# Gate and cached-value stage of a two-layer decoder step: another order of loads and of TensorE work

## What was changed

The 18 value chunks are spread otherwise: one or two behind each half (tile) of a gate chunk, instead of two or three behind each whole gate chunk, and the last two stand between the halves of gate 7. In the queue each gate chunk behind the first is loaded ahead of the value chunk that would stand just before it. The heads of the second half of the samples are gathered after gate 7's second tile, not between its tiles, and VectorE takes their columns after the split of the first branch chunk. The first branch chunk is used in the order pooled 0, pooled 1, attention 0, attention 1.

```diff
--- before.py
+++ after.py
@@ -107,25 +107,39 @@
     return a.astype(np.float32), m.astype(np.float32), spread.astype(np.float32)
 
 
-V_BEHIND = (2, 3, 3, 3, 3, 2, 2, 0)
+V_BEHIND = ((1, 1), (1, 1), (2, 1), (1, 1), (2, 1), (1, 1), (1, 1), (2, 0))
 
 
 def value_steps():
 
     out, v = [], 0
-    for gate, n in enumerate(V_BEHIND):
-        out.append(("G", gate))
-        out += [("V", v + i) for i in range(n)]
-        v += n
+    for gate, behind in enumerate(V_BEHIND):
+        for x, n in enumerate(behind):
+            out.append(("G", gate, x))
+            out += [("V", v + i, 0) for i in range(n)]
+            v += n
     return out
 
 
 V_STEPS = value_steps()
 
 
+def value_loads():
+
+    out = [(kind, n) for kind, n, x in V_STEPS if x == 0]
+    for gate in range(1, KT):
+        i = out.index(("G", gate))
+        if out[i - 1][0] == "V":
+            out[i - 1], out[i] = out[i], out[i - 1]
+    return out
+
+
+V_LOADS = value_loads()
+
+
 def chunk_kinds():
 
-    steps = ["W" if kind == "G" else "C" for kind, _ in V_STEPS]
+    steps = ["W" if kind == "G" else "C" for kind, _ in V_LOADS]
     return ["W"] * N_IN + ["C"] * (N_CACHE // 2) + steps + ["W"] * (KT + N_DENSE)
 
 
@@ -226,6 +240,13 @@
 def column_job(n):
 
     return ("z", n) if n < 24 else ("zv", n - 24)
+
+
+def branch_tiles(i):
+
+    if i == 0:
+        return [("pb", 0), ("pb", 1), ("ab", 0), ("ab", 1)]
+    return [(name, 2 * i + x) for x in range(2) for name in ("pb", "ab")]
 
 
 def section_attention():
@@ -257,14 +278,14 @@
     for gate in range(KT):
         for x in range(2):
             js.append(((f"g{gate % 2}", gate // 2 * 2 + x), SIX))
-            if (gate, x) == (KT - 1, 0):
+            if (gate, x) == (KT - 1, 1):
                 js.append((("ex", 1), KPOOL))
         if gate == 0:
             js += [(("pt", 1), KPOOL), (("pn", 1), KPOOL)]
         elif gate == EX0_GATE:
             js.append((("ex", 0), KPOOL))
     for i in range(KT // 2):
-        js += [((name, 2 * i + x), None) for x in range(2) for name in ("pb", "ab")]
+        js += [(job, None) for job in branch_tiles(i)]
     js += [(("wo", c), (c,)) for c in range(KT)]
     return js
 
@@ -805,7 +826,7 @@
                 for c in range(C_CACHE, C_CACHE + N_CACHE // 2):
                     send_cache(c)
                 c = C_CACHE + N_CACHE // 2
-                for kind, n in V_STEPS:
+                for kind, n in V_LOADS:
                     if kind == "V":
                         send_cache(c)
                     else:
@@ -1200,32 +1221,32 @@
                         mm(S.ps(job)[32 * b:32 * b + 32], p, tile, False, last, full[S.bank(job)] if last else None, mixed=True)
                         release(n)
 
-                def gates(n):
+                def gates(n, x):
                     w = chunk(L, W_MERGE + n).rearrange("p a (k n) -> p a k n", k=KT)
-                    for x in range(2):
-                        project(S, (f"g{n % 2}", n // 2 * 2 + x), lambda a, k: w[:, a, k, 128 * x:128 * (x + 1)], xn_parts)
-                        if (n, x) == (KT - 1, 0):
-                            gather_heads(1)
-                    done.append(split_used)
-
-                for kind, n in V_STEPS:
+                    project(S, (f"g{n % 2}", n // 2 * 2 + x), lambda a, k: w[:, a, k, 128 * x:128 * (x + 1)], xn_parts)
+                    if x == 1:
+                        done.append(split_used)
+
+                for kind, n, x in V_STEPS:
                     if kind == "V":
                         cache_values(n)
                         continue
-                    gates(n)
-                    if n == 0:
+                    gates(n, x)
+                    if (n, x) == (0, 1):
                         turn_s_probs(1)
-                    elif n == EX0_GATE:
+                    elif (n, x) == (EX0_GATE, 1):
                         gather_heads(0)
+                    elif (n, x) == (KT - 1, 1):
+                        gather_heads(1)
 
                 for i in range(KT // 2):
                     w = chunk(L, W_BRANCH + i).rearrange("p a (b k n) -> p a b k n", b=2, k=4)
-                    for x in range(2):
-                        for b in range(2):
-                            if (i, x) == (0, 0):
-                                e.wait_ge(bl_ready.sem, bl_ready.at(L, b + 1))
-                            project(S, (("pb", "ab")[b], 2 * i + x), lambda a, k: w[:, a, b, k, 128 * x:128 * (x + 1)],
-                                    [branch_split[b][:, a] for a in range(2)], 4)
+                    for name, c in branch_tiles(i):
+                        b, x = ("pb", "ab").index(name), c % 2
+                        if c == 0:
+                            e.wait_ge(bl_ready.sem, bl_ready.at(L, b + 1))
+                        project(S, (name, c), lambda a, k: w[:, a, b, k, 128 * x:128 * (x + 1)],
+                                [branch_split[b][:, a] for a in range(2)], 4)
                     done.append(split_used)
                 for c in range(KT):
                     w = chunk(L, W_OUT + c // 2).rearrange("p a (k n) -> p a k n", k=KT)
@@ -1590,7 +1611,7 @@
                         job = (f"g{n % 2}", n // 2 * 2 + x)
                         S.wait_full(e, job)
                         S.freed(e.activation(gate[2 * job[1] + n % 2], S.ps(job)[:, 0:T], ACT.Sigmoid), job)
-                        if (n, x) == (KT - 1, 0):
+                        if (n, x) == (KT - 1, 1):
                             S.wait_read(e, ("ex", 1))
                             e.activation(branch_split[1][:, 0], attT, ACT.Copy).then_inc(bh_ready.sem, 1)
                     if n == 0:
@@ -1998,9 +2019,9 @@
                 for n in range(KT):
                     if n == EX0_GATE:
                         own_columns(0)
+                    split_low(L, W_MERGE + n + 1)
                     if n == KT - 1:
                         own_columns(1)
-                    split_low(L, W_MERGE + n + 1)
                     if n == 0:
                         new_probs(1)
                     elif n == 3:
```

## What the kernel has to compute

```python
# per layer: x (288 tokens: 256 prompt, 8 x 4 sample), D_MODEL = 1024, heads of 64, three groups of 8 heads
u, q, k, v, gates = project(rmsnorm(x), w_in, ...)     # gates: two of 1024 columns
pool_o = pool_branch(u, ...)
for gi in range(3):                                    # sample: the new keys and values behind the cached ones
    k_all = concatenate([cache[gi][:, :, 0], k]); v_all = concatenate([cache[gi][:, :, 1], v])
    o, l = band_attention_sample(q, k_all, v_all, ...)
att_o = combine_groups(outs, lses)
h = sigmoid(gates[0]) * (pool_o @ w_branch_pool) + sigmoid(gates[1]) * (att_o @ w_branch_attn)
x = x + h @ w_out
x = x + ffn(rmsnorm(x))                                # layer 0: dense SwiGLU, layer 1: top-2-of-8 experts
```

## The kernel as it stood

| | |
|---|---|
| median time of 3 runs | 2013.76 us (2012.53 to 2014.91) |
| span of the profiled execution | 2011.6 us |
| TensorE busy (PE) | 1935.2 us, 96% |
| VectorE busy (DVE) | 616.4 us, 31% |
| ScalarE busy (ACT) | 491.4 us, 24% |
| TensorE idle ahead of the matmuls from xn_split and w_split | 35.9 us, of it 23.6 us ended by VectorE's split (L1759) |
| chain that ended last | PE 90%, DMA 4%, DVE 4%, ACT 2% |
| stage of gates and values | about 272 to 368 us in layer 0, 890 to 984 us in layer 1 |

### One profiled run, no edit

One profiled execution on the slowest core, in us unless ns is written; L12 is line 12 of the kernel. 1 busy time (PEld: TensorE's weight loads), 2 busy tenths in 40 slices (PEclk: granted clock), 3 DMA queues, 4 the chain that ended last, 5 costly groups with the idle time before them and its releaser, 6 DMA issues.

```text
span 2011.6 us, 45346 instructions
## 1 busy us (share of the span) xinstructions
PE 1935.2 (96%) x20758; PEld 1331.4 (66%) x20759; DVE 616.4 (31%) x1036; ACT 491.4 (24%) x756; POOL 163.8 (8%) x236
## 2 busy tenths in 40 slices
PE   6999988999998999998989999999999999999998
PEld 5998866999998998876875353544435353444535
DVE  4455632554445345642442110010101001010111
ACT  3434432344433444532331000000000000000000
POOL 0113100113311112300100000000000000000000
PEclk9999998999999999999999999999999999999999
DMA  7543688745545444479735999999999999999996
GB/s 235 165 138 119 222 276 292 234 144 167 168 168 165 141 142 158 145 259 317 265 131 183 389 389 367 396 379 387 365 395 381 377 397 371 388 370 395 373 384 250
DMA packets 211728, 552.66 MB, mean 275 GB/s; under 512 B 11362, under 2 KB 107658, under 8 KB 195008
## 3 DMA queue, kind: packets, MB, share of 16 engines
q1 hardware_dynamic: 207184, 541.67, 74.2%
q0 software_dynamic: 3072, 8.00, 1.2%
q10 hardware_dynamic: 1280, 0.06, 0.1%
HBM read 542.28 MB, written 7.76 MB: 273 GB/s over the span
## 4 chain that ended last, share of the span: by engine, by line
PE 90%; DMA 4%; DVE 4%; ACT 2%; issue 1%; POOL 0%; DVEq 0%; SPq 0%; ACTq 0%; POOLq 0%
PE psum L903 83%; PE psum L911 7%; DMA low_part<-in_w_in 3%; DVE w_split L1759 2%; ACT w_split L1480 2%; DMA high_part<-in_const_a 0%; DVE high_part L1770 0%; DVE high_part L1766 0%; DVE xn_split L1774 0%; DVE low_part L1752 0%; DVE low_part L2215 0%; DVE low_part L1853 0%; ACT high_part L1457 0%; DVE high_part L1858 0%; ACT high_part L1466 0%
## 5 line engine op out<-in xcount | busy, mean ns | idle before, releaser
L903 PE MATMUL psum<-low_part 128*32 128x512 f32 (+3 forms) x6926 | 676.7, 527 | 6.8 <-ACT low_part L1453 4.7
L903 PE MATMUL psum<-xn_split,w_split 128*128 128x288 f32 x3744 | 528.8, 302 | 35.9 <-DVE w_split L1759 23.6
L903 PEld LDWEIGHTS psum<-xn_split,w_split 128*128 128x128 f32 x3744 | 514.0, 192 | 61.0 <-DVE w_split L1759 33.6
L903 PEld LDWEIGHTS psum<-low_part 128*32 128x32 f32 (+2 forms) x6926 | 241.0, 114 | 398.5 <-issue 390.7
L1759 DVE TENSOR_TENSOR w_split<-low_part,w_split 128x2048 fp32r<-128x2048 f32 x105 | 240.9, 2294 | 369.5 <-ACT w_split L1480 369.3
L903 PE MATMUL psum<-low_part,high_part 128*32 128x256 f32 (+3 forms) x6636 | 346.1, 360 | 3.4 <-DVE low_part L1752 2.3
L903 PEld LDWEIGHTS psum<-low_part,high_part 128*32 128x32 f32 (+1 forms) x6636 | 217.6, 111 | 128.8 <-issue 15.8
L1480 ACT ACTIVATE w_split<-low_part 128x2048 fp32r<-128x2048 f32 x105 | 200.9, 1913 | 364.5 <-PE psum L903 228.6
L911 PE MATMUL psum<-high_part,low_part 128*128 128x128 f32 (+3 forms) x1004 | 131.5, 281 | 13.2 <-DMA high_part<-in_const_a 9.8
L1453 ACT ACTIVATE high_part<-psum 128x384 f32<-128x384 f32 (+2 forms) x72 | 32.4, 498 | 440.4 <-PE psum L911 410.8
L911 PEld LDWEIGHTS psum<-high_part,low_part 128*128 128x128 f32 (+3 forms) x1004 | 111.1, 142 | 34.8 <-issue 19.4
(11 more groups left out here) (151 smaller groups left out, 994.5 us busy)
## 6 DMA issues: line engine op xcount, KB each, us to landing
low_part<-in_we_down SPq DMA_DIRECT2D x112, 1024.0 KB, 7.9
low_part<-in_cache_kv_g SPq DMA_DIRECT2D x72, 1024.0 KB, 5.5
low_part<-in_we_gate SPq DMA_DIRECT2D x64, 1024.0 KB, 8.0
low_part<-in_we_up SPq DMA_DIRECT2D x64, 1024.0 KB, 7.3
low_part<-in_w_in SPq DMA_DIRECT2D x56, 1024.0 KB, 5.2
low_part<-in_we_gate SPq DMA_DIRECT2D x64, 768.0 KB, 7.0
low_part<-in_we_up SPq DMA_DIRECT2D x64, 768.0 KB, 6.6
low_part<-in_w_dense SPq DMA_DIRECT2D x33, 1024.0 KB, 5.2
```

Of the source, the lines that this page charges most:

```text
L903: signal(e.matmul(out, lhsT, rhs, start=start, stop=stop, skip_group_check=mixed), inc)
```

## A guess before measuring

It took TensorE and the loads to bound each other in the stage of gates and cached values. About 6 us per layer, with the gather's 3 us set against 4 us saved, summed to 12 us: 2002 us, range 1994 to 2010.

## On the chip

Change in run time: -1.4%.

The changed kernel took 1985.22 us (median of 4) against 2014.34 us for the kernel before in the same comparison: a ratio of 0.9856, 95% interval 0.9842 to 0.9869, or some 29 us less. One of the four executions ran at a granted clock of 0.75 and took 2462.51 us; the ratio leaves it out, and the median of the other three is 1984.35 us. The profiled execution took 1986.09 us, with a span of 1984.3 us against 2011.6 us, 27.3 us less. The predicted 2002 us and its lower bound of 1994 us were both too high.

A forecast was written before the change was run, and what follows sets the result against it.

The forecast's parts named there:

- What bounds the stage: Gates and cached values: TensorE and loads bound each other; TensorE lacks the next gate chunk's split, ScalarE idling 12.83 us.
- The term that was mis-sized: the loads: Gates and cached values: loads at 0.95 to 1.0 in half the stage; about 6 us per layer back.
- these waits (22 us): TensorE idle time on the gate split: 23.6 us by the page, some 22 us in the two stages.
- The clock: Stages of gates and cached values: the lowered clock costs about 7 us more in layer 0, 5 us in layer 1.
- The gather's wait: End of the stage: VectorE takes the branch split before the second half's head columns, so the gather may wait some 3 us.
- The saving that stood against it: End of the stage: 4 us saved by no longer waiting for gate 7's split.
- The prediction's way to the slower side: Late gather and attention branch's split stall TensorE 5 us per layer, loads gain nothing: 2019 us; chance of slower 0.05.
- The pooled tiles first: First branch chunk: pooled tiles come first and cover most of the chain to the attention branch; no size given.
- That the gain lasts: After the stage: what follows is bound by TensorE, so the gain lasts; sum 12 us.

## Afterwards

### Why the prediction had the direction and the waits right and the size less than half

**The main cause.** TensorE used to stop for gate chunks that landed late and then had to be split for 4.2 us. The kernel took 1985.2 us instead of 2014.3 us because both parts of that wait went at once: gate chunks land ahead of a value chunk, so that their split is covered, and value slots come free after a 3.4 us tile of gate work instead of a 6.6 us chunk, so that the loads pause less. With the loads reordered alone the kernel took 1994.4 us, with the work spread and the loads in the order of use 1995.1 us: 17 us each, where both together gave 29 us. Both parts shorten the same waits, so that the sum is less. Each part is needed with the other in place too: the changed kernel with whole gate chunks and its own order of loads took 2002.4 us, 9 us of the 29.

**What bounds the stage: right.** The prediction named the split of the next gate chunk as what TensorE lacked, and a queue held up by full slots as its reason. In the kernel before ScalarE began to split gate chunk 2 at 293.4 us, in the changed kernel at 284.7 us. The kernel before had four such waits in the stage of layer 0 (timeline of TensorE; the bracket is the idle time and what ended it):

```profile
297.71 8.18 PE L903 MATMUL psum<-xn_split,w_split 128*128 128x288 f32 x48 [3.51 <-DVE w_split L1759]
...
311.43 8.17 PE L903 MATMUL psum<-xn_split,w_split 128*128 128x288 f32 x48 [2.82 <-DVE w_split L1759]
...
340.34 9.17 PE L903 MATMUL psum<-xn_split,w_split 128*128 128x288 f32 x48 [5.02 <-DVE w_split L1759]
...
351.30 6.66 PE L903 MATMUL psum<-xn_split,w_split 128*128 128x288 f32 x48
...
360.87 3.46 PE L903 MATMUL psum<-xn_split,w_split 128*128 128x288 f32 x24 [1.05 <-DVE w_split L1759]
```

In the changed kernel no wait for a split is left in either stage. The Trainium skill, page "Perfetto Trace Analysis", section "Optimization Strategy", says that the same gap repeating on the engine that should be saturated can mean that there is no room for the next tile, by the number of buffers or the size of tiles. The trace agrees: besides the four waits of TensorE, between 270 and 365 us the DMA queue waited 76.6 us for TensorE to free slots. Here an earlier release of the same five slots, with the new order of loads, was enough.

**The term that was mis-sized: the loads.** The prediction held that not all of the idle time would come back, since the loads ran at 0.95 to 1.0 in half of the stage, and counted 6 us per layer by the idle DMA share. The measured stage became 14.3 and 13.6 us shorter. Two things were wrong. Over the whole stage of layer 0 the share had been 0.87 of 95.4 us, which is 12.4 us idle, twice the term; in layer 1 it was 11.2 us. And 0.95 to 1.0 was no ceiling: the changed kernel shows a stretch of 20 us with a share of 1.06 and 375 GB/s, where the stretch read as full (0.99) had moved 325 GB/s. In layer 0 some 10 us of the 14.3 us came out of the idle share, 12.4 us before and 2.4 us after, and the rest out of busier use. The profile before already showed faster loads, in the experts of layer 1 (GB/s in 40 slices of the span, 50 us each):

```profile
GB/s 235 165 138 119 222 276 292 234 144 167 168 168 165 141 142 158 145 259 317 265 131 183 389 389 367 396 379 387 365 395 381 377 397 371 388 370 395 373 384 250
```

In the 20 us from 1600 us the share was 1.00 there, at 399 GB/s. The Trainium skill, page "Perfetto Trace Analysis", section "Roofline", puts the per-core share of the HBM peak at 358 GB/s and the practical ceiling of a single core at about 120% of it. That is some 430 GB/s, an estimate from that page. The trace agrees: 375 and 399 GB/s lie above the first figure and below the second.

**The sum that would have held.** Taken from TensorE's side, the stage can fall to its work at full clock. In layer 0 the waits for splits were 12.4 us. The gate chunks behind the three longest of them took 8.18, 8.17 and 9.17 us instead of 6.67 us, another 5.5 us. The change adds work: a whole gate chunk took 6.60 us from start to start and two halves take 2 x 3.39 us, and a value chunk alone takes 0.99 us against 0.91 us in a group of three, some 2.3 us per layer. The prediction put this work at nothing. A spell of lower clock in the changed kernel costs 1.6 us. That is 12.4 + 5.5 - 2.3 - 1.6 = 14.0 us, and the stage gave 14.3 us. Layer 1 had 10.9 us of waits (1.6 us of them for a copy out of PSUM, TensorE's result memory) and 4.5 us of clock: 13.1 us by the same sum, 13.6 us measured. The prediction had these waits (22 us) and the clock (7 and 5 us, somewhat too much) in hand, but capped their return by the loads.

**The clock.** That it would come back with the waits was right. The granted clock of the stage rose from 0.93 to 0.98 in layer 0 and from 0.94 to 1.00 in layer 1. In the slow gate chunk that starts at 297.71 us it was 0.50, the level of 1.2 GHz, from 298.7 us on, and 1.00, the level of 2.4 GHz, from 301.7 us on. The Trainium skill, page "TensorE: Matmul & The Clock Gate", section "What's actually happening", says that the clock follows how busy TensorE has been, and has just the two levels of 1.2 and 2.4 GHz. The trace agrees for the six waits of 2.41 to 5.02 us in the two stages, each with a gate chunk of 8.17 to 9.17 us behind it instead of 6.67 us. It shows besides a fall with no wait ahead of it, in layer 0 of the changed kernel (last section); that one cost 1.6 us, and its cause stays open.

**The gather's wait: the step did not come true.** The prediction set 3 us of waiting at the late gather of the heads against 4 us saved at gate 7, as VectorE now splits the first branch chunk ahead of the head columns. In the changed kernel TensorE doesn't wait there, because that chunk's split began at 347.9 us instead of 359.6 us; in layer 0 the columns were done 0.7 us before the gather. The risk is real, though: with the work spread and the loads in the order of use TensorE waited 1.4 and 1.7 us there, and with whole gate chunks 3.5 and 4.1 us. The saving that stood against it was too high as well: the wait at gate 7 had been 1.05 us in layer 0, 0.27 us in layer 1, and not 4 us. The prediction's way to the slower side, 5 us of such stalls in each layer and nothing gained, would make 2024 us by its own terms and not 2019 us.

**The pooled tiles first: right and small.** With the old order of the first branch chunk TensorE waited 1.22 us in each layer for the split of the attention branch. In the changed kernel there is no such wait.

**That the gain lasts: right.** The two stages became 27.9 us shorter in the profiled execution and the span 27.3 us.

What stays open: a ring of more than five slots was not tried, the new numbers of value chunks were not taken back with the loads in the order of use, and the moves of the gather and of the head columns were not undone by themselves.

### What to carry to other kernels

When one in-order queue feeds a consumer that needs preparation and one that does not, put the load that needs the preparation one place ahead, so that the chunk landing last is the cheap one; here a gate chunk cost its landing and 4.2 us, a value chunk only its landing. Release ring slots in small, even steps, and price it: the half chunks cost 2.3 us of TensorE work per layer, and with the new order of loads they removed 18 us of waits and low clock in layer 0. To size such a change, take the share of idle loads and TensorE's work at full clock over the whole stage, not over the stretches that look full.

### What the runs showed of the hardware

A DMA share of 0.95 to 1.0 in this profile is no limit: with the same chunks the share reached 1.06 and 375 GB/s over 20 us. Equal shares can stand for unequal rates: 0.99 went with 325 GB/s in the stage before, 1.00 with 399 GB/s in the experts of layer 1.

TensorE's clock can fall with no idle time in the profile. In layer 0 of the changed kernel TensorE was busy in every stretch, and yet the granted clock dropped where the first value chunks of the second half begin, whose group holds matmuls over 32 rows (timeline of TensorE, then the stretch from 320 to 324 us, with a clock of 0.69):

```profile
315.94 6.13 PE L924 MATMUL psum<-low_part 32*128 32x512 f32 x22
322.00 3.66 PE L924 MATMUL psum<-xn_split,w_split 128*128 128x288 f32 x24
```

```profile
320.00:324.00 4.00, 4.00 (x25) 2.22 (x18) 1.83 (x1) 0.00 (x0) 0.00 (x0) 0.69 0.36 103
```

The same group in layer 1 took 4.69 us at full clock:

```profile
919.61 4.69 PE L924 MATMUL psum<-low_part 32*128 32x512 f32 x22
924.23 3.46 PE L924 MATMUL psum<-xn_split,w_split 128*128 128x288 f32 x24
```

It cost 1.6 us. With the old order of the first branch chunk the lowered stretch was in layer 1 instead. With whole gate chunks and the new numbers it was in both layers, again with no wait just ahead: 30 such matmuls took 7.25 us, against 5.69 us in the kernel before. What decides which layer is hit is not settled.
